# Rotary queries and keys of a retention mixer: turned by VectorE at PSUM eviction in place of permutation products on TensorE

## The chip, the cores and the metric

One core of one Trainium2 chip runs the whole program. The metric is the device time in microseconds (us) of one execution, the median over the runs shown. The engines are called as in the profile: PE (TensorE), PEld (its weight loads), DVE (VectorE), ACT (ScalarE), POOL (GpSimd) and SP (SyncE, which issues all DMAs here).

## The reference

Two decoder layers run over 256 prompt tokens and 8 x 8 sample tokens, 320 columns in all. Each layer projects the input x (1024 features) into the inputs of four token mixers: A (mLSTM), B (retention with rotary queries and keys), C (HGRN2) and D (a short gated convolution). Each mixer's result goes through its own projection, is gated by a sigmoid of a projection of x, and the sum goes through w_out, a layer norm, a squared-ReLU feed-forward of 4096 and a second layer norm. What the change touches is the rotation in mixer B:

```python
def _rope(x, pos):
    half = x.shape[-1] // 2
    inv = ROPE_BASE ** (-jnp.arange(half, dtype=jnp.float32) / half)
    ang = pos[:, None] * inv[None, :]
    cos = jnp.cos(ang)[None, :, None, :]
    sin = jnp.sin(ang)[None, :, None, :]
    x1, x2 = x[..., :half], x[..., half:]
    return jnp.concatenate([x1 * cos - x2 * sin, x1 * sin + x2 * cos], -1)
...
    qb = _rope(heads(q_b, H_B), pos)
    kb = _rope(heads(k_b, H_B), pos) * DH_B ** -0.5
    hB, Sr1 = _retention_chunked(qb, kb, heads(v_b, H_B), log_gamma, Sr0)
```

## The kernel before, in words

Features lie on the 128 partitions and the 320 tokens on the free axis. The dense work of a layer is cut into 181 slots (`slots_of_layer`, L68). A slot takes one weight tile of 128 x 1024 values (512 KB) and makes 24 products of 320 columns with it: each of its eight 128 x 128 blocks is split into a high and a low part, and `dense` (L1331 to L1335) multiplies high by high, high by low and low by high. A slot's tile goes through a ring of three buffers: SP loads `raw` (L550), ACT or DVE rounds it to `whi` (`split_hi`, L642 and L871, three slots ahead), POOL subtracts to get `wlo` (L621, two instructions a tile), and PE waits for each half of it.

A slot's result lies in one of three PSUM banks (`gps`). An engine empties it (`evict`: L645 for ACT, L891 for DVE) and counts up `tile_free` of that engine; `frees` (L138) says which engine, and `tile_bank` (L1337) makes PE wait for that count before it writes into the bank three tiles later. A copy such as a query or a key is one ACT instruction (L682). The gates and the sigmoid inputs pass between ACT and DVE in several instructions.

The slots of a layer run in this order (numbers within the layer): 0 to 44 are the inputs of C, D and A, 45 to 56 gates and projection of C, 57 to 60 the values vB, 61 to 64 the queries qB, 65 to 68 the keys kB, 69 to 72 gB, 73 to 84 gates (`gate`) and projection (`br`, two tiles a slot) of A, 85 to 96 those of D, 97 to 108 those of B, then w_out, up and down.

Beside the slots run the mixers, as stages. `schedule_of_layer` (L207) writes one fixed order for all engines: `chain` lists the stages, each with the slot from which it is due, and a stage is put behind a slot when it is due and when the planner's cost (`COST`, L198, in slots) of the stage ahead of it has passed. All engines walk through that one list. Each does its own phases of a stage in program order, and so an engine that waits in a phase also holds what stands behind it in its list: evictions, weight splits and later stages. `PHASES` (L169) names the phases of a stage, the engine of each and what it waits for; ("fin", -1, 1) is phase 1 of the stage fin of the head before.

Behind slots 57, 59, 63 and 65 stands a stage `conv` of one head of mixer D on DVE (L1141 to L1156, 9 instructions at SBUF operands). Around them stand the stages of mixer A: numA1 behind 58, finA1 behind 61, a_scoreA2 behind 62, numA2 behind 64, a_sqA2 behind 66, finA2 behind 67, a_scoreA3 behind 68, numA3 behind 70. On DVE, fin has a phase that updates the states (L1129 to L1140, phase 1) and one that normalises and gates the result (L1121 to L1127). The first PE phase of a_score (L1531) waits for phase 1 of fin of the head before. On SP, the store of a fin's states (L566 to L569) and that of the convolution's states (L574) stand in line ahead of the weight loads of later slots and wait for the DVE phase that makes their data.

Mixer B's head has five stages: `b_rope`, `b_score`, `num`, `b_mean`, `fin`. In b_rope, PE multiplies the query and the key by a permutation matrix that swaps the halves of the partitions (L1537, L1538, in f32), and DVE makes x * cos + swapped * sin in six instructions and the decayed sample queries in a seventh (L1098 to L1106). The four heads stand behind slots 75 to 98.

Of the kernel before, what the change touches and what calls it, by code (L numbers as in the profile page):

```python
# [17 lines left out]
ALU = mybir.AluOpType  # L18
# [6 lines left out]
P = 128  # L25
DEPTH, SEQ, NB, DS = 2, 256, 8, 8
# [111 lines left out]
def frees(tile):  # L138
    kind, a, _ = tile
    if kind == "vt":  # L140
        return "act"
    return "dve" if kind != "in" or a in ("fC", "qC", "gC", "gB", "xD") else "act"


def hi_engine(c):
# [15 lines left out]
def rounded(engine, n):  # L161
# [16 lines left out]
    "a_exp": (("act", BEFORE), ("dve", 0)),  # L178

    "a_score": (("pe", ("fin", -1, 1)), ("dve", 0), ("act", 0), ("dve", 2)),  # L180
    "b_rope": (("pe", ("fin", -1, 1)), ("dve", 0)),
    "b_score": (("pe", ("b_rope", 0, 1)), ("dve", 0)),

    "numC": (("pe", ("fin", -1, 2)), ("act", 0), ("pe", ("fin", -1, 1)), ("act", (2, ("fin", -1, 3))), ("dve", ("fin", -1, 0))),
    "numA": (("pe", (("a_score", 0, 1), ("fin", -1, 2))), ("act", 0), ("pe", ("a_score", 0, 3)), ("act", 2), ("dve", 3)),
    "a_sq": (("act", ("num", 0, 4)),),
    "numB": (("pe", (("b_rope", 0, 1), ("fin", -1, 2))), ("act", 0), ("pe", ("b_score", 0, 1)),
             ("act", (2, ("fin", -1, 3))), ("dve", ("fin", -1, 0))),
    "b_mean": (("pe", ("num", 0, 3)), ("dve", 0), ("act", 1)),

# [5 lines left out]
}  # L196

COST = {"c_log": 1, "c_first": 1, "c_level": 2, "c_last": 4, "a_gate": 1, "a_cum": 1, "a_row": 2, "a_exp": 1,  # L198
        "a_score": 2, "b_rope": 2, "b_score": 1, "numC": 1, "numA": 2, "a_sq": 1, "numB": 1, "b_mean": 1,
        "finC": 2, "finA": 1, "finB": 1}  # L200


# [4 lines left out]
def schedule_of_layer():  # L207

    index = {s: i for i, s in enumerate(SLOTS)}
    last = lambda kind: index[("in", kind, H - 1)]  # L210
    chain = [("c_log", "C", h, last("fC") + 1) for h in range(2)]
    chain += [("c_first", "C", h, last("qC") + 1) for h in range(H)]
    chain += [("c_level", "C", i, last("gC") + 2) for i in range(len(LEVELS) + 1)] + [("c_last", "C", 0, last("gC") + 1)]
    for h in range(H):
        chain += [("num", "C", h, 0), ("fin", "C", h, 0)]
    chain += [("a_gate", "A", 0, index[("in", "ifA", 0)] + 1), ("a_cum", "A", 0, 0), ("a_row", "A", 0, 0), ("a_exp", "A", 0, 0)]
    for h in range(H):
        chain += [("a_score", "A", h, 0), ("num", "A", h, 0), ("a_sq", "A", h, 0), ("fin", "A", h, 0)]
    for h in range(H):
        chain += [("b_rope", "B", h, last("gB") + 3), ("b_score", "B", h, 0), ("num", "B", h, 0),  # L220
                  ("b_mean", "B", h, 0), ("fin", "B", h, last("gB") + 1)]

    before = {index[("gate", "C", 0)]: "C", index[("br", "A", 0)]: "A", index[("br", "B", 0)]: "B"}

    beside = {index[("in", "vB", 0)] + i: ("mix", "conv", "D", h) for h, i in enumerate((0, 2, 6, 8))}
    beside.update({index[("gate", "D", h)]: ("mix", "d_split", "D", h) for h in range(2)})
    out, free_at = [], 0
    for i, slot in enumerate(SLOTS):
        if i in before:
            while any(c[1] == before[i] for c in chain):  # L230
                out.append(("mix", *chain.pop(0)[:3]))
        out.append(("slot", i))
        while chain and chain[0][3] <= i and free_at <= i:
            stage = chain.pop(0)
            out.append(("mix", *stage[:3]))
            name = stage[0] if stage[0] in COST else stage[0] + stage[1]
            free_at = max(free_at, i) + COST[name]
        if i in beside:
            out.append(beside[i])
    assert not chain  # L240
    return out
# [55 lines left out]
def last_tile_of(stage, n, h):  # L297

    if n == "D":
        return LTILES.index(("in", "bD", h) if stage == "conv" else ("br", "A", KD - 1))  # L300
    name = {"c_log": ("in", "fC", 2 * h + 1), "c_first": ("in", "qC", h), "a_gate": ("in", "ifA", 0),
            "a_score": ("in", "kA", h), "b_rope": ("in", "kB", h), "num": ("vt", "v" + n, h),
            "fin": ("in", {"C": "gC", "A": "oA", "B": "gB"}[n], h)}.get(stage)
    return None if name is None else LTILES.index(name)

# [47 lines left out]


HALF = KD // 2
TG = T + 2
SHIFT_DVE = 3
HEADS_PER_LAYER = 3 * H
# [2 lines left out]
def trunk(nc, w, x, cst, par, ifb, st, n0, m0, cb, y_out, sp_out, ss_out, n_out, m_out, c_out):  # L361
    with ExitStack() as ctx:
# [71 lines left out]
        def c_(name, rows=P):  # L434
            off, n = CONST_AT[name]
            return con[0:rows, off:off + n]
# [189 lines left out]
        def _(act):  # L626
# [18 lines left out]
            def evict(layer, i):  # L645
# [3 lines left out]
                bank = gps[g % BANKS]  # L649
                ps = bank[:, 0:T]  # L650
                t = tt[:, g % BANKS, :]
                if kind in ("br", "out", "down") or a == "xD":
                    return
                act.wait_ge(slot_done, layer * NSLOT + TILE_SLOT[i] + 1)
                free = tile_free["act"]
# [5 lines left out]
                elif kind == "up":  # L661
                    act.wait_ge(up_fixed, KF * layer + a + 1)
                    nc.scalar.activation(t, ps, ACT.Relu, bias=zg[:, g % BANKS, 1:2]).then_inc(act_part, 1)  # L663
                elif sigmoids(LTILES[i]):

                    if g >= BANKS and gates_before(g - BANKS + 1):
                        act.wait_ge(gate_ready, gates_before(g - BANKS + 1))
                    if kind == "gate":
                        j = KD * BRANCH[a] + b
                        link(nc.scalar.activation(t, ps, ACT.Abs, bias=prm[:, layer, PBG + j:PBG + j + 1]))  # L670
                    else:
                        link(nc.scalar.activation(t, ps, ACT.Abs))
                    link(nc.scalar.activation(t, t, ACT.Exp, scale=-1.0))
                    nc.scalar.activation(t, t, ACT.Ln, bias=1.0).then_inc(act_part, 1)  # L674
                elif a[0] == "v":
                    nc.scalar.activation(vf[:, b % 2, :], ps, ACT.Copy).then_inc(free, 1)
                elif a == "ifA":
                    nc.scalar.activation(iff_fm[:, :], bank[0:2 * H, 0:T], ACT.Identity,
                                         bias=bif[:, layer:layer + 1]).then_inc(free, 1)
                elif a in ("qA", "kA", "qB", "kB"):  # L680
                    dst = (q_of if a[0] == "q" else k_of)(a[1], b)
                    nc.scalar.activation(dst, ps, ACT.Copy, scale=KSCALE if a[0] == "k" else 1.0).then_inc(free, 1)  # L682
                else:
                    nc.scalar.activation(bd[:, b, :], ps, ACT.Copy).then_inc(free, 1)
# [156 lines left out]
        def _(dve):  # L841
# [49 lines left out]
            def evict(layer, i):  # L891
# [11 lines left out]
                if kind == "up":  # L903
# [4 lines left out]
                    if a == 0:  # L908
                        dve.wait_ge(ln_rstd, 2 * layer + 1)
                    V.tensor_tensor(ps, ps, rs[:, :], ALU.mult).then_inc(up_fixed, 1)  # L910
                if kind == "br" or a == "xD":
                    dve.wait_ge(slot_done, layer * NSLOT + TILE_SLOT[i] + 1)
                else:
                    act_parts[0] += 1
                    dve.wait_ge(act_part, act_parts[0])
# [11 lines left out]
                elif kind == "br":  # L927
# [8 lines left out]
                    link(V.tensor_tensor(ps, ps, mix[:, b, :], ALU.add))  # L936
                    link(V.tensor_copy(ah[:, b, :], ps))
                    V.tensor_tensor(al[:, b, :], ps, ah[:, b, :].bitcast(F32), ALU.subtract).then_inc(free, 1)  # L938
                elif a == "xD":
                    V.memset(ud[:, b, 0:2], 0.0)  # L940
                    V.tensor_tensor(ud[:, b, 2:2 + SEQ], ps[:, 0:SEQ], bd[:, b, 0:SEQ], ALU.mult)
# [81 lines left out]
            def phase(stage, n, h, k, layer, done):  # L1023
# [69 lines left out]
                elif stage == "a_score":  # L1093
# [1 line left out]
                    link(V.tensor_tensor(queries()[:, h, :, :], per_seq(xp[2][:, T:384]), per_seq(za[:, 0, h, SEQ:T]), ALU.mult))  # L1095
                    done(V.tensor_tensor(per_seq(qn[:, :]), queries()[:, h, :, :],
                                         n0s[:, layer, h, :].unsqueeze(2).to_broadcast([P, NB, DS]), ALU.mult))
                elif stage == "b_rope":  # L1098
                    for i in range(2):
                        V.tensor_tensor((sq, rs)[i][:, :], xp[i][:, 0:T], c_("sin"), ALU.mult)  # L1100
                        last = V.tensor_tensor(zc[:, i, h, :], zc[:, i, h, :], c_("cos"), ALU.mult)
                    link(last)
                    V.tensor_tensor(zc[:, 1, h, :], zc[:, 1, h, :], rs[:, :], ALU.add)
                    link(V.tensor_tensor(zc[:, 0, h, :], zc[:, 0, h, :], sq[:, :], ALU.add))
                    done(V.tensor_tensor(queries()[:, h, :, :], per_seq(zc[:, 0, h, SEQ:T]),
                                         per_seq(c_("inter")[:, h * NS:(h + 1) * NS]), ALU.mult))  # L1106
                elif stage == "b_score":
                    d = c_("dtab").rearrange("p (h c) -> p h c", h=H)[:, h, :]
                    V.tensor_tensor(pt[:, h, 0:256], xp[1][:, 0:256], d[:, 0:256], ALU.mult)
                    V.tensor_tensor(pt[:, h, 256:384], xp[1][:, 256:384], d[:, 0:128], ALU.mult)  # L1110
                    done(V.tensor_tensor(pt[0:NS, h, 384:SP4], xp[1][0:NS, 384:SP4], d[0:NS, 256:320], ALU.mult))
# [216 lines left out]
        def _(pe):  # L1328
# [165 lines left out]
            def phase(stage, n, h, k, layer, rows, done):  # L1494
# [36 lines left out]
                elif stage == "a_score":  # L1531
# [1 line left out]
                    M(xp[0][:, 0:SP4], idb[:, :], negb[:, :], start=False, stop=True, skip_group_check=True)  # L1533
                    scores(xp[1], n, h)
                    done(M(xp[2][:, 0:384], sel[:, h, :], topr[:, :], start=True, stop=True, skip_group_check=True))
                elif stage == "b_rope":
                    M(xp[0][:, 0:T], c_("perm"), zc[:, 0, h, :], start=True, stop=True)  # L1537
                    done(M(xp[1][:, 0:T], c_("perm"), zc[:, 1, h, :], start=True, stop=True))  # L1538
                elif stage == "b_score":
                    done(scores(xp[1], n, h))  # L1540
                elif stage == "num" and k == 0:
# [185 lines left out]
```

## Time and profile before

| | us |
|---|---|
| median of 3 runs | 1541.93 (1540.0 to 1542.19) |
| the profiled execution, its own time | 1540.52 |
| its span, first to last instruction | 1538.7 |
| PE busy | 1497.9 (97%) |
| PEld busy | 1447.1 (94%) |
| DVE busy | 989.6 (64%) |
| POOL busy | 961.7 (62%) |
| ACT busy | 665.3 (43%) |
| mean granted clock of PE | 0.993 of full speed |

The span is what the trace covers; the execution's time holds 1.8 us around it. A busy share is that of all instructions of an engine over the whole span. A matmul's duration in the records is longer than the distance at which matmuls follow each other, since they are pipelined; work on PE is therefore measured here from start to start.

### The profile page before, as it was taken

What the parts mean: (1) busy time and instruction counts of PE and PEld (TensorE: products, weight loads), DVE (VectorE), ACT (ScalarE), POOL (GpSimd) and SP (SyncE); (2) the same over time, 40 slices, a digit from 0 to 9 for tenths busy, and PEclk for the clock granted to TensorE, in tenths of its full rate; (3) what the DMA queues carried; (4) which work ended last, traced back from release to release, by engine and by line L of the source; (5) the groups of instructions that cost most, each with busy time, mean ns of one, the idle gap of its engine ahead of it and who ended that gap; (6) DMA issues with size and microseconds to landing.
All of it is one profiled execution on the core that took longest, in us unless ns stands there. A gap on an engine that the chain in (4) does not pass through costs nothing.

```text
span 1538.7 us, 26451 instructions
## 1 busy us (share of the span) xinstructions
PE 1497.9 (97%) x10298; PEld 1447.1 (94%) x10298; DVE 989.6 (64%) x1949; ACT 665.3 (43%) x1222; POOL 961.7 (62%) x749
## 2 busy tenths in 40 slices
PE   8999999999999999999899999999999999999996
PEld 7899999999999999999899998999999999999996
DVE  3974366777876777734448744567778677777344
ACT  5534444444444444433345354443444445444333
POOL 7666555555556667777766664555556566777774
PEclk9999999999999999999999999999999999999998
DMA  8343453444544444444434335443454354444452
GB/s 287 112 129 120 152 182 122 157 140 136 172 153 155 142 140 143 150 152 149 137 110 125 123 110 176 169 142 115 140 181 155 112 166 124 153 149 151 151 151 76
DMA packets 66260, 223.36 MB, mean 145 GB/s; under 512 B 8024, under 2 KB 12632, under 8 KB 66136
## 3 DMA queue, kind: packets, MB, share of 16 engines
q1 hardware_dynamic: 66136, 221.67, 45.1%
q8 instruction: 82, 1.34, 0.4%
q14 instruction: 42, 0.34, 0.1%
HBM read 206.07 MB, written 15.58 MB: 144 GB/s over the span
## 4 chain that ended last, share of the span: by engine, by line
PE 89%; DVE 6%; ACT 2%; issue 2%; DMA 1%; SPq 0%; DVEq 0%; ACTq 0%
PE gps L1333 26%; PE gps L1335 26%; PE gps L1334 25%; PE xp L1569 2%; PE xp L1513 1%; DMA raw<-in_w 1%; PE xp L1571 1%; PE xp L1474 1%; DVE zc L1028 1%; PE xp L1561 1%; PE xp L1484 1%; DVE whi L871 1%; PE gps L1463 1%; PE xp L1463 1%; PE xp L1492 0%
## 5 line engine op out<-in xcount | busy, mean ns | idle before, releaser
L621 POOL TENSOR_TENSOR wlo<-raw,whi 128x512 fp32r<-128x512 f32 x724 | 945.8, 1329 | 558.5 <-ACT whi L642 337.1
L1333 PE MATMUL gps<-xh,whi 128*128 128x320 f32 (+1 forms) x2000 | 640.4, 320 | 19.5 <-DVE xl L853 7.5
L1335 PE MATMUL gps<-xh,wlo 128*128 128x320 f32 (+1 forms) x2000 | 622.7, 311 | 0.0
L1334 PE MATMUL gps<-xl,whi 128*128 128x320 f32 (+1 forms) x2000 | 622.4, 311 | 0.0
L642 ACT ACTIVATE whi<-raw 128x1024 fp32r<-128x1024 f32 x258 | 272.4, 1056 | 353.0 <-PE gps L1335 282.5
L1333 PEld LDWEIGHTS gps<-xh,whi 128*128 128x128 f32 x2000 | 378.7, 189 | 27.8 <-POOL wlo L621 7.2
L1334 PEld LDWEIGHTS gps<-xl,whi 128*128 128x128 f32 x2000 | 380.3, 190 | 3.2
L1335 PEld LDWEIGHTS gps<-xh,wlo 128*128 128x128 f32 x2000 | 379.8, 190 | 0.0
L1333 PE MATMUL gps<-ah,whi 128*128 128x320 f32 x640 | 199.2, 311 | 0.5 <-DVE al L938 0.3
L1334 PE MATMUL gps<-al,whi 128*128 128x320 f32 x640 | 197.8, 309 | 0.0
L1335 PE MATMUL gps<-ah,wlo 128*128 128x320 f32 x640 | 197.7, 309 | 0.0
L871 DVE CAST whi<-raw 128x1024 fp32r<-128x1024 f32 x104 | 78.6, 756 | 95.0 <-PE gps L1335 59.4
L1333 PEld LDWEIGHTS gps<-ah,whi 128*128 128x128 f32 x640 | 120.1, 188 | 1.9 <-DVE al L938 1.6
L1334 PEld LDWEIGHTS gps<-al,whi 128*128 128x128 f32 x640 | 120.1, 188 | 0.3
L1335 PEld LDWEIGHTS gps<-ah,wlo 128*128 128x128 f32 x640 | 120.1, 188 | 0.0
L670 ACT ACTIVATE tt<-gps,prm 128x320 f32<-128x320 f32 x64 | 33.8, 528 | 130.9 <-PE gps L1335 130.9
L663 ACT ACTIVATE tt<-gps,zg 128x320 f32<-128x320 f32 x64 | 33.8, 529 | 130.7 <-DVE gps L910 130.7
L1333 PE MATMUL gps<-yh,whi 128*128 128x320 f32 x256 | 81.0, 316 | 5.0 <-DVE tt L926 3.0
L1334 PE MATMUL gps<-yl,whi 128*128 128x320 f32 x256 | 79.0, 309 | 0.0
L1335 PE MATMUL gps<-yh,wlo 128*128 128x320 f32 x256 | 79.0, 309 | 0.0
L918 DVE SCALAR_TENSOR_TENSOR gps<-gps,zg,tt 128x320 f32<-128x320 f32 x64 | 35.8, 559 | 42.0 <-ACT tt L663 42.0
L925 DVE TENSOR_SCALAR gps<-gps,prm 128x320 f32<-128x320 f32 x64 | 35.7, 557 | 33.1 <-ACT tt L674 33.0
(307 smaller groups left out, 1840.5 us busy)
## 6 DMA issues: line engine op xcount, KB each, us to landing
raw<-in_w SPq DMA_DIRECT2D x362, 512.0 KB, 3.5
s<-in_st SPq DMA_DIRECT2D x24, 512.0 KB, 4.7
out_ss<-s SPq DMA_DIRECT2D x24, 512.0 KB, 2.7
con<-in_cst SPq DMA_DIRECT2D x4, 462.0 KB, 5.5
out_sp<-pst SPq DMA_DIRECT2D x24, 64.0 KB, 2.6
mix<-in_x SPq DMA_DIRECT2D x4, 320.0 KB, 5.3
out_y<-mix SPq DMA_DIRECT2D x8, 160.0 KB, 1.9
ee<-in_cst SPq DMA_DIRECT2D x1, 224.0 KB, 4.8
```

Source lines behind the costliest of these rows:

```text
L621: nc.gpsimd.tensor_tensor(wlo[:, c % RING, half, :], raw[:, c % RING, half, :], whi[:, c % RING, half, :].bitcast(F32), ALU.subtract).then ...
L642: nc.scalar.activation(whi[:, c % RING, :, :], raw[:, c % RING, :, :], ACT.Copy).then_inc(hi_done["act"], 1)
L663: nc.scalar.activation(t, ps, ACT.Relu, bias=zg[:, g % BANKS, 1:2]).then_inc(act_part, 1)
L670: link(nc.scalar.activation(t, ps, ACT.Abs, bias=prm[:, layer, PBG + j:PBG + j + 1]))
L871: V.tensor_copy(whi[:, c % RING, :, :], raw[:, c % RING, :, :]).then_inc(hi_done["dve"], 1)
L918: link(V.scalar_tensor_tensor(out=ps, in0=ps, scalar=zg[:, g % BANKS, 1:2], in1=t, op0=ALU.add, op1=ALU.mult))
L925: link(V.tensor_scalar(ps, ps, prm[:, layer, PBG + j:PBG + j + 1], 0.0, ALU.add, ALU.min))
L1333: M(out, hi, xhi, start=start, stop=False)
L1334: M(out, hi, xlo, start=False, stop=False)
L1335: return M(out, lo, xhi, start=False, stop=stop)
L1463: last = nc.tensor.transpose(out_bank[0:n, i * P:(i + 1) * P], src[:, lo:lo + n], ident)
L1569: M(xp[1 + i][:, j * P:(j + 2) * P], kt[rows, 2, :], vm[rows, j:j + 2, :], start=True, stop=True, tile_position=(32 * i, 0), skip_group_ch ...
```

## The change

Queries and keys of mixer B are emptied from PSUM by DVE instead of ACT. DVE multiplies each half of the partitions by the sine table and writes the product to the other half of the buffer `tt`, multiplies the bank by the cosine table in place, and subtracts the one from the other into `zc`; the key's scale goes in as the scalar of these instructions. The stage b_rope goes, with its two products a head on PE and its DVE work; its seventh DVE instruction moves into b_score. b_score takes over b_rope's due slot and its planner cost of 2, and numB waits for b_score. By the planner's rule the stages of B then stand behind other slots: b_scoreB0, numB0, b_meanB0 and finB0 behind 75, 77, 78 and 79, those of head 1 behind 80, 82, 83 and 84, of head 2 behind 85, 87, 88 and 89, of head 3 behind 90, 92, 93 and 94 (the last fin stood behind 98). Nothing moves ahead of slot 75. No DMA and no buffer is added.

```diff
 def frees(tile):
...
-    return "dve" if kind != "in" or a in ("fC", "qC", "gC", "gB", "xD") else "act"
+    return "dve" if kind != "in" or a in ("fC", "qC", "gC", "gB", "xD", "qB", "kB") else "act"
...
-    "b_rope": (("pe", ("fin", -1, 1)), ("dve", 0)),
-    "b_score": (("pe", ("b_rope", 0, 1)), ("dve", 0)),
+    "b_score": (("pe", ("fin", -1, 1)), ("dve", 0)),
...
-    "numB": (("pe", (("b_rope", 0, 1), ("fin", -1, 2))), ("act", 0), ("pe", ("b_score", 0, 1)),
+    "numB": (("pe", (("b_score", 0, 1), ("fin", -1, 2))), ("act", 0), ("pe", ("b_score", 0, 1)),
...
-        "a_score": 2, "b_rope": 2, "b_score": 1, "numC": 1, "numA": 2, "a_sq": 1, "numB": 1, "b_mean": 1,
+        "a_score": 2, "b_score": 2, "numC": 1, "numA": 2, "a_sq": 1, "numB": 1, "b_mean": 1,
...
-        chain += [("b_rope", "B", h, last("gB") + 3), ("b_score", "B", h, 0), ("num", "B", h, 0),
+        chain += [("b_score", "B", h, last("gB") + 3), ("num", "B", h, 0),
                   ("b_mean", "B", h, 0), ("fin", "B", h, last("gB") + 1)]
...
# ACT, evict
-                elif a in ("qA", "kA", "qB", "kB"):
+                elif a in ("qA", "kA"):
...
# DVE, evict
-                if kind == "br" or a == "xD":
+                if kind == "br" or a in ("xD", "qB", "kB"):
                     dve.wait_ge(slot_done, layer * NSLOT + TILE_SLOT[i] + 1)
...
+                elif a in ("qB", "kB"):
+                    size = KSCALE if a == "kB" else 1.0
+                    for r in range(2):
+                        here, there = slice(HP * r, HP * (r + 1)), slice(HP * (1 - r), HP * (2 - r))
+                        last = V.scalar_tensor_tensor(out=t[there, :], in0=ps[here, :], scalar=size, in1=c_("sin")[here, :],
+                                                      op0=ALU.mult, op1=ALU.mult)
+                    link(last)
+                    link(V.scalar_tensor_tensor(out=ps, in0=ps, scalar=size, in1=c_("cos"), op0=ALU.mult, op1=ALU.mult))
+                    V.tensor_tensor(zc[:, int(a == "kB"), b, :], ps, t, ALU.subtract).then_inc(free, 1)
...
# DVE, phase
-                elif stage == "b_rope":
-                    for i in range(2):
-                        V.tensor_tensor((sq, rs)[i][:, :], xp[i][:, 0:T], c_("sin"), ALU.mult)
-                        last = V.tensor_tensor(zc[:, i, h, :], zc[:, i, h, :], c_("cos"), ALU.mult)
-                    link(last)
-                    V.tensor_tensor(zc[:, 1, h, :], zc[:, 1, h, :], rs[:, :], ALU.add)
-                    link(V.tensor_tensor(zc[:, 0, h, :], zc[:, 0, h, :], sq[:, :], ALU.add))
-                    done(V.tensor_tensor(queries()[:, h, :, :], per_seq(zc[:, 0, h, SEQ:T]),
-                                         per_seq(c_("inter")[:, h * NS:(h + 1) * NS]), ALU.mult))
                 elif stage == "b_score":
                     d = c_("dtab").rearrange("p (h c) -> p h c", h=H)[:, h, :]
+                    V.tensor_tensor(queries()[:, h, :, :], per_seq(zc[:, 0, h, SEQ:T]),
+                                    per_seq(c_("inter")[:, h * NS:(h + 1) * NS]), ALU.mult)
...
# PE, phase
-                elif stage == "b_rope":
-                    M(xp[0][:, 0:T], c_("perm"), zc[:, 0, h, :], start=True, stop=True)
-                    done(M(xp[1][:, 0:T], c_("perm"), zc[:, 1, h, :], start=True, stop=True))
```

## Rows read from the trace of the kernel before

**Rows 1.** The page: span, busy time and share of two engines.

```profile
span 1538.7 us, 26451 instructions
...
PE 1497.9 (97%) x10298; PEld 1447.1 (94%) x10298; DVE 989.6 (64%) x1949; ACT 665.3 (43%) x1222; POOL 961.7 (62%) x749
```

**Rows 2.** Timeline of PE, first b_rope: start us, length us, engine, line.

```profile
355.14 0.31 PE L1335 MATMUL gps<-xh,wlo 128*128 128x320 f32 x1
355.29 0.70 PE L1537 MATMUL xp<-zc,con 128*128 128x320 f32 x2
355.82 0.70 PE L1538 MATMUL xp<-zc,con 128*128 128x320 f32 x2
...
356.51 0.31 PE L1334 MATMUL gps<-xl,whi 128*128 128x320 f32 x1
```

**Rows 3.** Timeline of PE, slot 78 of the first layer; in brackets the idle time before.

```profile
364.90 0.42 PE L1333 MATMUL gps<-yh,whi 128*128 128x320 f32 x1 [0.41 <-DVE tt L926]
```

**Rows 4.** Groups by line and form: count, busy us, mean ns of one, idle before.

```profile
L931 DVE TENSOR_TENSOR gps<-gps,zc 128x320 f32<-128x320 f32 x48 | 24.0, 499 | 20.5 <-PE gps L1335 16.9 <-ACT zc L695 2.3
...
L949 DVE SCALAR_TENSOR_TENSOR tt<-gps,tt 128x320 f32<-128x320 f32 x32 | 15.5, 485 | 6.2 <-ACT tt L674 6.0
...
L1101 DVE TENSOR_TENSOR zc<-zc,con 128x320 f32<-128x320 f32 x16 | 13.0, 813 | 0.0
...
L888 DVE TENSOR_TENSOR zc<-gps,tt 128x320 f32<-128x320 f32 x24 | 11.6, 485 | 5.4 <-ACT tt L704 5.4
...
L682 ACT ACTIVATE zc<-gps 128x320 f32<-128x320 f32 x16 | 6.7, 419 | 0.0
...
L1100 DVE TENSOR_TENSOR rs<-xp,con 128x320 f32<-128x320 f32 x8 | 3.9, 481 | 0.0
```

**Rows 5.** Timeline of DVE, first layer, from a_scoreA2 to the state update of finA2.

```profile
296.75 0.15 DVE L1094 COPY dec<-xp 128x8 f32<-128x8 f32 x1
...
299.23 0.68 DVE L1020 TENSOR_TENSOR vm<-va,own 64x512 f32<-64x512 f32 x1
...
300.90 1.32 DVE L1152 SCALAR_TENSOR_TENSOR conv<-ud,prm,conv 128x64 f32<-128x64 f32 x1
...
303.58 0.27 DVE L1152 SCALAR_TENSOR_TENSOR conv<-ud,prm,conv 128x64 f32<-128x64 f32 x1
...
305.44 0.16 DVE L1156 COPY cou<-ud 128x16 f32<-128x16 f32 x1
307.17 0.49 DVE L1114 TENSOR_TENSOR sq<-sq,xp 128x320 f32<-128x320 f32 x1 [1.56 <-ACT sq L741]
...
309.88 0.49 DVE L1116 TENSOR_TENSOR hh<-xp,sq 128x320 f32<-128x320 f32 x1
...
315.94 0.16 DVE L1156 COPY cou<-ud 128x16 f32<-128x16 f32 x1
319.53 0.29 DVE L1130 COPY pst<-xp 128x128 f32<-128x128 f32 x1 [3.43 <-PE xp L1571]
...
320.07 2.15 DVE L1138 SCALAR_TENSOR_TENSOR s<-s,dec,xp 128x128 f32<-128x128 f32 x8
```

**Rows 6.** Timeline of PE, first product of a_scoreA3, in either layer.

```profile
322.89 0.36 PE L1532 MATMUL xp<-capr,sel 128*128 128x448 f32 x1
...
1086.31 0.36 PE L1532 MATMUL xp<-capr,sel 128*128 128x448 f32 x1
```

**Rows 7.** Timeline of POOL, beside the third convolution stage.

```profile
300.70 2.68 POOL L621 TENSOR_TENSOR wlo<-raw,whi 128x512 fp32r<-128x512 f32 x2 [2.72 <-ACT whi L642]
```

**Rows 8.** Timeline of SP's DMA issues behind the last convolution stage.

```profile
316.52 0.91 SPq L550 DMA_DIRECT2D raw<-in_w  x2
```

**Rows 9.** PE at the second layer's start, then stretches: length, busy of PE, PEld, DVE, ACT, POOL, granted clock, DMA.

```profile
769.86 0.60 PE L1333 MATMUL gps<-xh,whi 128*128 128x320 f32 x1 [6.20 <-DVE xl L1271]
...
765.00:766.00 1.00, 0.00 (x0) 0.00 (x0) 1.00 (x2) 0.37 (x1) 1.00 (x2) 0.77 0.00 0
...
775.00:776.00 1.00, 1.00 (x6) 1.00 (x5) 1.00 (x4) 0.60 (x2) 0.00 (x0) 0.61 0.67 274
```

More of the change, by code:

```diff
@@ L301, in last_tile_of @@
     name = {"c_log": ("in", "fC", 2 * h + 1), "c_first": ("in", "qC", h), "a_gate": ("in", "ifA", 0),
-            "a_score": ("in", "kA", h), "b_rope": ("in", "kB", h), "num": ("vt", "v" + n, h),
+            "a_score": ("in", "kA", h), "b_score": ("in", "kB", h), "num": ("vt", "v" + n, h),
             "fin": ("in", {"C": "gC", "A": "oA", "B": "gB"}[n], h)}.get(stage)
@@ L355 @@
 HALF = KD // 2
+HP = P // 2
 TG = T + 2
@@ L651, in evict @@
                 t = tt[:, g % BANKS, :]
-                if kind in ("br", "out", "down") or a == "xD":
+                if kind in ("br", "out", "down") or a in ("xD", "qB", "kB"):
                     return
```

## The prediction

> **What bounds the kernel now.** I read the page first: PE is busy 1497.9 of 1538.7 us, DVE 989.6 [rows 1]. So PE's own order of work sets the end: what leaves PE is gained in full if nothing makes PE wait, and a wait that the change puts on PE is paid in full. The timeline of PE gives the price of what goes, the groups by line the price of what comes to DVE, and the timelines of DVE and PE side by side over slots 61 to 69 show whether PE must wait. The waits of PE between 290 and 380 us hold one entry, of 0.41 us [rows 3]: PE does not wait for DVE at the keys and queries today.
>
> **What goes from PE.** Eight stages b_rope (4 heads, 2 layers). Dense products follow each other at 0.15 us (355.14 to the next start at 355.29 [rows 2]). From the last product before the first b_rope (355.14) to the second product behind it (356.51) is 1.37 us; without the stage it would be two steps, 0.30. One stage costs 1.07 us, eight cost 8.6 us. The 0.41 us at 364.90 [rows 3] is PE waiting for DVE's gate eviction right behind b_rope's DVE work; that work is gone, so I take the 0.4 back too. Together -9.0 us.
>
> **What goes from ACT.** 16 copies of 0.419 us [rows 4], 6.7 us. ACT has time to spare; I cost this at nothing, and ACT's order gets only earlier.
>
> **What comes to DVE.** 16 evictions of four instructions. No row shows a product that reads one half of the partitions and writes the other. The nearest have the same 320 columns and a PSUM input: 0.481 (PSUM times a table to SBUF, L1100), 0.485 (with an immediate scalar, L949), 0.499 (back into PSUM, L931), 0.485 (PSUM and tt into zc, L888) [rows 4]. One eviction: 2 x 0.48 + 0.50 + 0.485 and two links of 0.03 = 2.0 us. Bounds: 1.8 if neighbours overlap, 2.3 if crossing halves costs 0.15 on each of two products; I take 2.0, the plain sum of the rows. What b_rope did on DVE (products of 0.48 and 0.81 [rows 4]) is about as much, 3.5 us a head; so DVE's total hardly changes. It is moved, though, from slots 75 to 95, where DVE had room, to slots 61 to 68.
>
> The Trainium skill (VectorE: DVE Perf Modes, Two Vector instructions with no wait between them) says that an instruction starting in another quadrant of partitions than the one before waits until that one has finished. By it the two sine products don't overlap, as my plain sum has it; without it each eviction would be some 0.1 us shorter, and the wait below 0.5 us shorter. No run here shows it yet.
>
> **Where that work lands.** DVE walks its list in order, so I replay it from finA1's end at 296.8 in the first layer, with the pieces of [rows 5]: a_scoreA2 296.75 to 299.91, 3.2 us; conv of head 2 up to 305.60, 5.7; numA2 307.17 to 310.37, 3.2; conv of head 3 up to 316.10, 5.7; finA2's state update 319.53 to 322.22, 2.7. That is 20.5 us in a stretch of 25.4; the rest are two waits, 1.56 and 3.43. Into it come qB1, qB2, qB3, kB0, kB1 and kB2: 12.0 us (qB0 falls in a wait of DVE before finA1 and is free). 32.5 us of work from 296.8 ends at 329.3, and no input of it is late: PE and ACT have delivered each before DVE gets there.
>
> PE comes to a_scoreA3 at 322.89 [rows 6], and its first phase waits for exactly this state update. So at today's durations **PE would wait 6.4 us** there. This is the upper bound.
>
> Today's durations hold contention, however. L1152 takes 1.32 us for 64 columns [rows 5] while POOL's pair from 300.70 to 303.38 runs [rows 7]; the same instruction at 303.58, without POOL, takes 0.27 [rows 5]. Each conv has about three such instructions, some 3 us of its 5.7, a_scoreA2 one (0.8). Put later by the evictions, they meet POOL less: POOL has no work between slot 69's pair (ends 317.2) and slot 70's, whose load is issued only when conv of head 3 is over [rows 8]. Laying the shifted list beside POOL's pairs, I get a_scoreA2 2.4, conv 5.3, numA2 3.2, conv 3.9, update 2.7 = 17.5, with 12.0 = 29.5, end at 326.3 to 327. **I take a wait of 3.8 us a layer**, between 0 (all contention gone, 5 us less work and evictions of 1.8) and 6.4. The second layer has the same pattern 763.42 us later [rows 6], so 7.6 us in all.
>
> Other places that are late by this: a_scoreA3's wait lets DVE catch up. kB3 is evicted at about 332 to 333, and PE needs that bank at slot 71, about 339. Weight tiles 70 and 71, held in SP's queue behind conv of head 3 (issued 316.52 today [rows 8], some 3.5 us later then), are needed at 332 and 339 and take 3.6 us to land and 3.7 to split: not late. Tile 72, held behind finA2's update, is needed at 342 and ready by 339. I cost these at nothing; their cover is the wait itself, and with no wait they would be short by 1 us at most.
>
> **The stages of B** stand closer, but the spacing that matters (fin, one slot, the next head's first product) is as before, and DVE has 3.5 us less work a head there. Nothing gained or lost beyond the rows above.
>
> **The clock.** The trace has one pause of PE of that kind: 6.20 us before the second layer [rows 9]. The granted clock was 0.77 over the microsecond from 765, so it fell to half at about 765.5, 1.9 us into the pause (which began at 763.66), and came back at about 775.8 (0.61), 5.9 us after work resumed at 769.86. Half speed (1.2 of 2.4 GHz) over these 5.9 us costs 2.9 us. A pause of 3.8 us is longer than those 1.9 but shorter than 6.2; between 0 and 2.9 us a layer I take 1.5, so 3.0 us.
>
> **Sum:** -9.0 + 7.6 + 3.0 = **+1.6 us** on the profiled execution's 1540.5. The median of the runs is 1.4 us above that execution; the same difference on it gives **1543.5 us**. Two executions of this kernel differ by 2 us, so I call changes within 0.2% (3.1 us) the same.
>
> **Rivals.**
> 1. *DVE keeps up* (faster). The contention leaves with the shift, evictions overlap, and PE waits at most 1 us a layer, without a fall of the clock: -9.0 + 2 = -7 us, 1535. For it: 20.5 us of DVE work hold up to 7 us of contention. Against it: even with all of it gone, 13.5 + 12.0 = 25.5 us of work end at 322.3, just at PE's 322.89, and POOL is busy half of that stretch. Chance 0.2.
> 2. *The pause also costs the clock in full* (slower). The place is a_scoreA3 in each layer; it decides from a pause of 1.9 us on. -9.0 + 7.6 + 2 x 2.9 = +4.4 us, 1546.3; with the wait at its bound of 6.4 it is +9.6 us, 1551.5. For it: the row at 765 us. Against it: that pause followed 2.5 us of thin statistics products. Chance 0.33. The Trainium skill (TensorE: Matmul & The Clock Gate, What's actually happening) has the same in words: an idle array is put to half rate, and only sustained work brings it back.
> 3. *The rotation is no cheaper on DVE*, and only its place changes: true by my sum (32 against 28 us). It is no case of its own; it is why the stall appears.
>
> **Chances.** My forecast (wait of 3 to 5 us, clock partly lost, within 3.1 us of before) 0.45; rival 1 0.2; rival 2 0.33; 0.02 for things unseen on the slow side. So faster 0.20, same 0.45, slower 0.35. The range must reach from most of rival 1 to most of rival 2: 1536 (-6) to 1549 (+7).
>
> **What would show it.** In the trace after: PE idle before L1532's product of a_scoreA3 in both layers, released by DVE's state update L1138, 3 to 5 us; none of the products by the permutation; DVE evictions of 2.0 us each; the granted clock below 1.00 right behind that pause; PE busy about 8.6 us less at full clock; in the B stages no new idle time. I am wrong if PE doesn't idle there (then faster), if the evictions take other than 2.0 us, if PE idles at banks (L1333 released by DVE zc) instead, or if the clock stays at 1.00 through the pause (then -1.4 us and still the same).

## The result

| | us |
|---|---|
| changed kernel, median of 11 runs | 1545.53 (1543.39 to 1547.03) |
| kernel before, median of its 11 runs on the same chip (one of them took 5607.62) | 1540.0 |
| ratio | 1.0033 [1.0025, 1.0041] |
| changed kernel, the profiled execution's own time | 1544.45 (before 1540.52) |

The change costs about 5 us. It lies inside the range given, but on the slow side of the 0.2% that was called "the same". The time falls near the forecast of 1543.5; the difference does not: +1.6 us was forecast, +5.1 (by the ratio) to +5.5 (by the medians) measured, and +3.9 stand between the two profiled executions. Part of the nearness is luck: 1543.5 was built on a median of 3 runs, 1541.93, where 11 runs give 1540.0.

The page of the changed kernel, against [rows 1]:

```profile
span 1542.7 us, 26403 instructions
...
PE 1493.0 (97%) x10266; PEld 1442.7 (94%) x10266; DVE 994.1 (64%) x1965; ACT 660.0 (43%) x1206; POOL 961.1 (62%) x749
```

PE is busy 4.9 us less, DVE 4.5 us more, and the span is 4.0 us longer. So PE idles, or works at a lower clock (its instructions then count as busy for longer), by more than it saved. Where the idle time is, the timeline of PE says (start, length, line, and in brackets the idle time before with what ended it); in [rows 6] the same product has no bracket at all:

```profile
326.53 0.47 PE L1534 MATMUL xp<-capr,sel 128*128 128x448 f32 x1 [3.14 <-DVE s L1140]
...
338.56 0.43 PE L1494 MATMUL xp<-con,seen 128*128 128x64 f32 x2 [1.10 <-ACT seen L735]
...
394.52 0.43 PE L1494 MATMUL xp<-con,seen 128*128 128x64 f32 x2 [0.27 <-ACT seen L735]
...
1090.54 0.74 PE L1534 MATMUL xp<-capr,sel 128*128 128x448 f32 x1 [3.14 <-DVE s L1140]
```

The first and the last are a_scoreA3 in the two layers, released by the state update of finA2, as forecast. The other two were not forecast. The row at 394.52 repeats at 418.72 and 442.92 and at three places of the second layer. The wait of 0.41 in [rows 3] is gone, and so are all products by the permutation.

Both kernels run the same slots, so the start of the second product of each slot can be compared. After minus before, in us, as it grows along the program:

| stretch | layer 1 | layer 2 |
|---|---|---|
| up to slot 59 | +0.37 | |
| from slot 60 to 69, with a_scoreA3 | +3.37 | +4.95 |
| slots 70 and 71 (layer 1: the wait at numA3; layer 2: the clock) | +1.28 | +0.76 |
| slots 72 to 99, the stages of B | -3.25 | -2.79 |
| from slot 99 of layer 1 to slot 60 of layer 2 | -0.81 | |
| sum | | +3.88 |

The evictions, by line and form (count, busy us, mean ns of one):

```profile
L943 DVE SCALAR_TENSOR_TENSOR tt<-gps,con 64x320 f32<-64x320 f32 x32 | 15.6, 489 | 6.8 <-PE gps L1465 6.2
...
L946 DVE SCALAR_TENSOR_TENSOR gps<-gps,con 128x320 f32<-128x320 f32 x16 | 8.0, 499 | 0.5
L947 DVE TENSOR_TENSOR zc<-gps,tt 128x320 f32<-128x320 f32 x16 | 7.9, 491 | 0.6
```

And DVE's timeline over the stretch that was replayed, against [rows 5]:

```profile
297.22 0.99 DVE L943 SCALAR_TENSOR_TENSOR tt<-gps,con 64x320 f32<-64x320 f32 x2
298.25 0.50 DVE L946 SCALAR_TENSOR_TENSOR gps<-gps,con 128x320 f32<-128x320 f32 x1
298.78 0.49 DVE L947 TENSOR_TENSOR zc<-gps,tt 128x320 f32<-128x320 f32 x1
...
303.58 0.56 DVE L1150 TENSOR_SCALAR conv<-ud,prm 128x256 f32<-128x256 f32 x1
...
308.17 0.17 DVE L1158 COPY cou<-ud 128x16 f32<-128x16 f32 x1
...
315.53 0.88 DVE L1150 TENSOR_SCALAR conv<-ud,prm 128x256 f32<-128x256 f32 x1
...
319.55 0.17 DVE L1158 COPY cou<-ud 128x16 f32<-128x16 f32 x1
...
324.33 2.15 DVE L1140 SCALAR_TENSOR_TENSOR s<-s,dec,xp 128x128 f32<-128x128 f32 x8
```

An eviction runs from 297.22 to 299.27, 2.05 us (2.0 forecast). The conv of head 2 takes 4.8 us (303.58 to 308.34; 5.3 was taken), that of head 3 takes 4.2 (3.9 was taken). The update ends at 326.48, inside the 326.3 to 327 of the replay, and PE starts 0.05 us behind it.

The granted clock around the two equal pauses (length, then busy of PE, PEld, DVE, ACT, POOL, the clock, DMA):

```profile
328.00:329.00 1.00, 1.00 (x8) 0.95 (x7) 1.00 (x1) 0.48 (x2) 1.00 (x2) 1.00 0.95 328
1088.00:1089.00 1.00, 0.00 (x0) 0.00 (x0) 0.96 (x7) 1.00 (x2) 0.03 (x1) 1.00 0.52 209
1089.00:1090.00 1.00, 0.00 (x0) 0.00 (x0) 1.00 (x5) 0.97 (x3) 1.00 (x1) 0.80 0.00 0
...
1095.00:1096.00 1.00, 1.00 (x6) 1.00 (x5) 0.95 (x3) 0.00 (x0) 0.00 (x0) 0.50 0.06 25
1096.00:1097.00 1.00, 1.00 (x7) 1.00 (x6) 0.93 (x3) 0.00 (x0) 0.00 (x0) 0.79 0.59 74
```

In the first layer the clock stays at 1.00; in the second it is at half (1.2 of 2.4 GHz) until about 1096.5. The same pause, behind the same products, had two outcomes.

ACT's timeline shows the two waits that were not forecast:

```profile
336.55 0.47 ACT L704 ACTIVATE tt<-tt 128x320 f32<-128x320 f32 x1 [3.02 <-DVE tt L958]
...
338.25 0.26 ACT L735 ACTIVATE seen<-xp 128x128 f32<-128x128 f32 x1
...
392.41 0.53 ACT L670 ACTIVATE tt<-gps,prm 128x320 f32<-128x320 f32 x1 [1.64 <-PE gps L1337]
...
393.85 0.45 ACT L695 ACTIVATE zc<-tt 128x320 f32<-128x320 f32 x1
394.20 0.26 ACT L735 ACTIVATE seen<-xp 128x128 f32<-128x128 f32 x1
```

At 336.55 ACT has stood for 3.02 us for DVE, which comes late from kB3's eviction (331.15 to 333.20) to its part of a gB tile. Behind that wait stand three sigmoid instructions and then L735, for which PE's numA3 waits 1.10 us. At 392.41 ACT empties a gate slot of D in four instructions, 1.9 us, and L735 of numB stands behind them: in the new order numB of heads 1 to 3 stands behind slots 82, 87 and 92, and those are gate slots. From the last dense product before numB to the next one it is 2.70 us (392.06 to 394.76); before, 2.21 (396.73 to 398.94).

### The profile page after: what moved, and what is told of

It reads as the page before. It is cut to its first block, busy times and chain, and to the rows that moved or that the text cites. A ratio compares the mean times of both kernels' runs of the same rounds, so it can differ in the third digit from the quotient of the medians.

```text
span 1542.7 us, 26403 instructions
## 1 busy us (share of the span) xinstructions
PE 1493.0 (97%) x10266; PEld 1442.7 (94%) x10266; DVE 994.1 (64%) x1965; ACT 660.0 (43%) x1206; POOL 961.1 (62%) x749
## 4 chain that ended last, share of the span: by engine, by line
PE 84%; DVE 10%; ACT 2%; issue 2%; DMA 1%; POOL 0%; SPq 0%; ACTq 0%; DVEq 0%
PE gps L1335 25%; PE gps L1337 25%; PE gps L1336 25%; PE xp L1568 2%; PE xp L1515 1%; PE xp L1570 1%; DMA raw<-in_w 1%; DVE tt L943 1%; DVE s L1140 1%; DVE zc L1037 1%; PE xp L1560 1%; PE xp L1494 1%; PE gps L1465 1%; DVE whi L871 0%; PE xp L1476 0%
```

## The experiments

Each run is compared with runs of the kernel before in its own batch: their median is 1539.89 for the first four and 1539.62 for the last four.

**conv_early.** Theory: the loss is DVE work met by DVE work in slots 61 to 68, so with the convolution's stages out of it the pause goes, and with it the clock and numA3's wait. Rival: the evictions' own place is at fault. The changed kernel, with the four conv stages behind slots 32, 35, 38 and 41:

```diff
-    beside = {index[("in", "vB", 0)] + i: ("mix", "conv", "D", h) for h, i in enumerate((0, 2, 6, 8))}
+    beside = {index[("in", "qA", 0)] + i: ("mix", "conv", "D", h) for h, i in enumerate((0, 3, 6, 9))}
```

> The changed kernel with the four convolution stages of mixer D moved from behind slots 57, 59, 63 and 65 to behind slots 32, 35, 38 and 41, where DVE is idle. Theory 1 (the loss is DVE's backlog in slots 61 to 68): 11 us of DVE work leave the stretch before finA2, PE's waits of 3.1 us at a_scoreA3 and 1.1 us at numA3 vanish, the clock stays at full speed there, and the kernel is 6 to 7 us faster than the kernel before (ratio 0.9955 to 0.996). Theory 2 (the loss lies in the new places of mixer B's stages, or in the evictions themselves, which hold PSUM banks longer): the convolution is beside the point, the time stays within 1.5 us of the changed kernel, 4 to 5 us above the kernel before.

Measured: 1537.06, ratio 0.9981 [0.9972, 0.999] to 1539.89 of the kernel before: 2.8 us faster. Against the changed kernel the two profiles differ by -3.17 and -1.28 us at slots 69 and 71 of layer 1 and by -4.73 and -1.04 at slots 69 and 70 of layer 2: both waits are gone, and the second layer's clock loss with them. The gain over the kernel before is smaller than the 6 to 7 us expected. In the profiles it is 4.1 us, and a new wait took 1.8 of what is missing, in the timeline of PE (and again at 978.61, 0.81 us); that the median gains 1.3 us less than the profile is not explained.

```profile
217.61 0.36 PE L1524 MATMUL xp<-af,con 128*128 128x4 f32 x2 [0.89 <-DVE af L1069]
```

SP's timeline of this kernel shows a part of why:

```profile
200.32 0.33 SPq L575 DMA_DIRECT2D out_c<-cou  x1
...
201.17 0.91 SPq L550 DMA_DIRECT2D raw<-in_w  x2
```

In the kernel before, SP issued these tiles much earlier:

```profile
196.28 1.92 SPq L550 DMA_DIRECT2D raw<-in_w  x2
```

The store of the convolution's states stands in SP's queue ahead of the loads and waits for DVE, so they leave 4.9 us later. The timeline of DVE of conv_early then shows it waiting for a tile, and its small instruction for a_cum beside POOL's pair (214.92 to 217.44), where it takes 0.72 us, not 0.17 as before:

```profile
214.14 0.69 DVE L871 CAST whi<-raw 128x1024 fp32r<-128x1024 f32 x1 [2.08 <-DMA raw<-in_w]
...
216.74 0.72 DVE L1069 SCALAR_TENSOR_TENSOR af<-iff,af 128x12 f32<-128x12 f32 x1 [0.77 <-ACT af L725]
```

**before_conv_early**, the control: the same edit in the kernel before.

> The kernel before with the same move of the convolution stages: the control. PE does not wait for DVE in slots 57 to 68 before the change, so theory 1 expects nothing from the move alone: within 1 us of the kernel before (0.9995 to 1.0007). If it is faster by 3 us or more, what conv_early gains is not the backlog of the rotation.

Measured: 1542.34, ratio 1.0013 [1.0004, 1.0022], 2.4 us slower, where at most 1 us was expected. The move alone costs the wait at a_cum (0.80 us at 218.33, and 0.87 at 978.37 in the second layer) and gains nothing. So what conv_early wins over the changed kernel is not a gain that the convolution's place would have given anyway.

**old_places.** Theory: the 0.27 us waits and the longer gaps of B come only from numB's new neighbours. The changed kernel with an empty stage that keeps b_rope's place and cost in the planner, so that B's stages stand behind their old slots:

```diff
+    "b_rope": (),
...
-        "a_score": 2, "b_score": 2, "numC": 1, "numA": 2, "a_sq": 1, "numB": 1, "b_mean": 1,
+        "a_score": 2, "b_rope": 2, "b_score": 1, "numC": 1, "numA": 2, "a_sq": 1, "numB": 1, "b_mean": 1,
...
-        chain += [("b_score", "B", h, last("gB") + 3), ("num", "B", h, 0),
+        chain += [("b_rope", "B", h, last("gB") + 3), ("b_score", "B", h, 0), ("num", "B", h, 0),
```

> The changed kernel with mixer B's stages at the places of the kernel before (an empty stage keeps b_rope's place and planner cost). Theory 1: both waits of mixer A stay as they are; only the three waits a layer of L1494 on ACT's copy of the states' product (0.27 us each, 0.48 us with the restart) go, since numB stands behind projection slots again: 2.9 us faster than the changed kernel, 1.5 to 3 us slower than the kernel before. Theory 2 (new places): it is faster than the kernel before by 4 us or more.

Measured: 1543.24, ratio 1.0024 [1.0014, 1.0033]. The six waits of 0.27 us are gone. Against before, slots 72 to 99 now give 4.83 us in layer 1 and 4.34 in layer 2, instead of 3.25 and 2.79: four times 1.08 in each, and in layer 1 some 0.5 for the wait of [rows 3]. In these slots of the profiles that is 3.1 us. Over the whole execution less is left: 2.1 us between the profiles, since slots 1 to 18 of layer 1, where the two kernels do the same work, took 1.4 us longer in this execution, and 1.4 us between the ratios (0.0009), with intervals that overlap. So the size stands on these slots and on the next run.

This run also shows the first layer in its other outcome. The timeline of PE:

```profile
327.46 0.47 PE L1535 MATMUL xp<-capr,sel 128*128 128x448 f32 x1 [3.14 <-DVE s L1141]
```

And the windows behind it, columns as above:

```profile
327.00:328.00 1.00, 0.54 (x3) 0.41 (x4) 1.00 (x3) 0.57 (x1) 1.00 (x2) 1.00 0.00 0
328.00:329.00 1.00, 1.00 (x4) 0.82 (x3) 0.96 (x2) 0.00 (x0) 1.00 (x2) 0.50 0.77 315
```

The pause is again 3.14 us, but the clock falls right behind it. Slots 69 and 70 lose 4.92 us instead of 3.4, and numA3 has no wait: a PE at half speed reaches numA3 so much later that ACT is there first (longer_eviction, below, where the clock falls in layer 1 too, has no such wait either). In these traces a layer pays the clock or numA3's wait, 1.3 to 2.7 us, and the two don't add up.

**conv_early_old_places**, both edits at once.

> Both moves on the changed kernel. If the two causes are separate they add: 9 to 10 us faster than the kernel before (ratio 0.9935 to 0.9945), which is the 8.6 us of the eight stages of permutation products and the 0.4 us wait behind the first of them, with no new wait of PE in mixers A and B.

Measured: 1533.29, ratio 0.9958 [0.9945, 0.997], 6.6 us faster than before, and 3.8 us faster than conv_early in the same batch. That is the price of numB's new neighbours a second time, by the medians. The profiles show 2.3 us in slots 72 to 99: the 3.1 of old_places less 0.8, since a wait like that of [rows 3] stands in the second layer here (0.54 us at 1124.50). Expected were 9 to 10 us over the kernel before and no new wait; the wait at a_cum (0.88 and 0.84 us) is still there and explains 1.7 of what is missing.

**longer_eviction.** Theory: PE's pause at a_scoreA3 is a queue of DVE work, so more work in it makes the pause longer almost one for one. The changed kernel with one more subtraction in each eviction, whose result nobody uses:

```diff
+                    link(V.tensor_tensor(conv[:, :], ps, t, ALU.subtract))
                     V.tensor_tensor(zc[:, int(a == "kB"), b, :], ps, t, ALU.subtract).then_inc(free, 1)
```

> The changed kernel with one more 128x320 subtraction (0.49 us and a link, 0.52 us) in each eviction of a query or key; the result of the added one isn't used. Theory 1 (a queue on DVE: each microsecond of work ahead of finA2's state update is a microsecond of PE's wait at a_scoreA3): six evictions stand in that stretch, so PE's wait there grows from 3.14 to about 6.2 us in both layers, 6.2 us over the changed kernel, and the clock falls in both layers, up to 1.5 us each more: ratio to the kernel before 1.0075 to 1.010. Rival (PE's waits come from something of fixed size, a load or a wait of ACT): PE's waits stay as they are, at most 1 us over the changed kernel.

Measured: 1551.37, ratio 1.0075 [1.0063, 1.0088], 6 us slower than the change by the medians, 6.8 by the profiles (1.4 of them ahead of slot 57, where the kernels do the same work). Timeline of PE:

```profile
331.16 0.74 PE L1535 MATMUL xp<-capr,sel 128*128 128x448 f32 x1 [5.37 <-DVE s L1141]
...
1097.85 0.74 PE L1535 MATMUL xp<-capr,sel 128*128 128x448 f32 x1 [4.44 <-DVE s L1141]
```

Six subtractions of 0.49 us are 2.9 us; the pause grew by 2.23 and 1.30 us, and 0.4 us more went into a wait at slot 65. That the rest was taken up by contention that moved is likely, but not shown. And now the clock fell in both layers, to 0.50 from about 328 and 1096 on.

**late_turn.** Theory: PE gains 1.07 us a stage wherever DVE does the rotation. The kernel before, with b_rope's place kept, its products gone, and DVE crossing the halves from SBUF, eight instructions a head:

```diff
-    "b_rope": (("pe", ("fin", -1, 1)), ("dve", 0)),
-    "b_score": (("pe", ("b_rope", 0, 1)), ("dve", 0)),
+    "b_rope": (("dve", ("fin", -1, 3)),),
+    "b_score": (("pe", (("b_rope", 0, 0), ("fin", -1, 1))), ("dve", 0)),
...
-                        V.tensor_tensor((sq, rs)[i][:, :], xp[i][:, 0:T], c_("sin"), ALU.mult)
+                        for r in range(2):
+                            here, there = slice(64 * r, 64 * (r + 1)), slice(64 * (1 - r), 64 * (2 - r))
+                            last = V.tensor_tensor((sq, rs)[i][there, :], zc[here, i, h, :], c_("sin")[here, :], ALU.mult)
```

> The kernel before with the permutation products gone, the copies still on ACT, and the rotation on DVE at b_rope's old places behind slots 75 to 93: four half products from SBUF, two cosine products and two subtractions a head. The amount of DVE work is a little above the changed kernel's, only the place differs. Theory 1 (the place decides): no wait at a_scoreA3 or numA3, 7 to 9 us faster than the kernel before (ratio 0.994 to 0.9955). Against it: these products have two SBUF inputs and can take 1.3 us beside POOL, so a head can take 7 us in place of 3.5; if that makes PE wait at the gates' banks, some of it is given back (ratio up to 0.998).

Measured: 1550.63, ratio 1.0072 [1.006, 1.0085]: about 11 us slower, where a gain was expected. A plain miss. Each stage does give its 1.08 us back (slots 76, 82, 88, 94), and PE then loses more than that in b_score and behind it. The kernel before had almost no room there. Its timeline of DVE:

```profile
359.67 0.48 DVE L1100 TENSOR_TENSOR sq<-xp,con 128x320 f32<-128x320 f32 x1
...
363.03 0.22 DVE L1105 TENSOR_TENSOR qw<-zc,con 128x64 f32<-128x64 f32 x1
```

And its PE:

```profile
363.42 0.59 PE L1468 MATMUL xp<-zc 128*128 128x256 f32 x2
```

DVE's rotation ends at 363.25 and b_score starts at 363.42: 0.17 us between them. The timeline of DVE in late_turn:

```profile
359.35 2.20 DVE L1102 TENSOR_TENSOR sq<-zc,con 64x320 f32<-64x320 f32 x2
361.56 0.98 DVE L1102 TENSOR_TENSOR rs<-zc,con 64x320 f32<-64x320 f32 x2
...
364.44 0.22 DVE L1109 TENSOR_TENSOR qw<-zc,con 128x64 f32<-128x64 f32 x1
```

And its PE:

```profile
364.81 0.67 PE L1472 MATMUL xp<-zc 128*128 128x256 f32 x2 [2.07 <-DVE qw L1109]
366.32 0.45 PE L1337 MATMUL gps<-yh,whi 128*128 128x320 f32 x1 [0.36 <-DVE tt L926]
```

The rotation takes 5.3 us instead of 3.6 (359.35 to 364.66), PE comes 1 us sooner, and waits 2.07 us. The gate eviction queued behind the rotation makes it wait again. The waits of the other heads are 0.74, 1.88 and 0.74 us, each with 0.42 behind it. Behind head 0 the clock falls too, in both layers, for 3.4 us each; slot 79 is 1.5 us longer by it, 3.1 us of the 11. The windows, columns as above:

```profile
367.00:368.00 1.00, 1.00 (x6) 1.00 (x5) 0.93 (x3) 0.72 (x1) 1.00 (x2) 0.50 0.00 0
```

**no_permutation.** To see what PE's products are worth with no more work on DVE: the kernel before without them, and with b_rope's seven DVE instructions in place, the sine products reading another buffer. The rotation is left out, so queries and keys are not turned.

```diff
-    "b_rope": (("pe", ("fin", -1, 1)), ("dve", 0)),
+    "b_rope": (("dve", ("fin", -1, 3)),),
...
-                        V.tensor_tensor((sq, rs)[i][:, :], xp[i][:, 0:T], c_("sin"), ALU.mult)
+                        V.tensor_tensor((sq, rs)[i][:, :], hh[:, :], c_("sin"), ALU.mult)
...
-                elif stage == "b_rope":
-                    M(xp[0][:, 0:T], c_("perm"), zc[:, 0, h, :], start=True, stop=True)
-                    done(M(xp[1][:, 0:T], c_("perm"), zc[:, 1, h, :], start=True, stop=True))
```

> The kernel before without b_rope's products on PE; DVE's instructions stay, but multiply another SBUF tile by the sine, so that queries and keys are not turned. It prices the removal alone: 8 stages of 1.07 us and no new wait, 8.6 us faster than the kernel before (ratio 0.9940 to 0.9948). If it is under 7 us, the price of a stage was read too high.

Measured: 1538.84, ratio 0.9995 [0.9986, 1.0004]: nothing, where 8.6 us was the price of the products. That price was not read too high: each stage gives its 1.08 us here too (slots 76, 82, 88 and 94). PE's timeline:

```profile
363.65 0.67 PE L1468 MATMUL xp<-zc 128*128 128x256 f32 x2 [0.92 <-DVE qw L1105]
...
365.16 0.41 PE L1333 MATMUL gps<-yh,whi 128*128 128x320 f32 x1 [0.36 <-DVE tt L926]
```

In layer 1 head 0 pays its 1.08 us back in full behind slot 77, head 2 pays 1.5, heads 1 and 3 pay 0.3. Layer 2 is the same but for head 0, which pays 3.3 us: its waits are 1.13 and 0.36, and behind them the clock falls for 3.4 us (1.5 us at slot 79):

```profile
1128.00:1129.00 1.00, 1.00 (x6) 1.00 (x5) 0.97 (x3) 0.12 (x1) 1.00 (x2) 0.50 0.00 0
```

Part of it is that DVE's products now read SBUF and meet POOL (at 359.21, 0.80 us for one that took 0.48 from PSUM). The sign is clear all the same: at b_score PE was close to waiting for DVE, and the products by the permutation on PE covered DVE's rotation, which no wait of the kernel before showed. **The 9 us can be had only because DVE's work leaves that place too.**

**early_spread.** The version that follows from all this: conv_early_old_places with the conv stages behind 32, 34, 36 and 38, so that SP's store and DVE's work are over before a_cum.

```diff
-    beside = {index[("in", "qA", 0)] + i: ("mix", "conv", "D", h) for h, i in enumerate((0, 3, 6, 9))}
+    beside = {index[("in", "qA", 0)] + i: ("mix", "conv", "D", h) for h, i in enumerate((0, 2, 4, 6))}
```

> The changed kernel with mixer B's stages at their old places and the four convolution stages behind slots 32, 34, 36 and 38. Against conv_early_old_places, whose convolutions stood behind 32, 35, 38 and 41 and put a wait of 0.8 us a layer on PE at a_cum (released by DVE), the last convolution is three slots further from a_gate: that wait goes, and the kernel is 1.5 us faster than that one, 8 to 9 us faster than the kernel before (ratio 0.994 to 0.995).

Measured: 1532.51 (1532.05 to 1533.62), ratio 0.9954 [0.9942, 0.9966], 7.1 us faster than before and 13 faster than the change as made. The page:

```profile
span 1530.3 us, 26403 instructions
...
PE 1488.9 (97%) x10266; PEld 1439.4 (94%) x10266; DVE 997.9 (65%) x1965; ACT 660.7 (43%) x1206; POOL 961.6 (63%) x749
```

And the timeline of PE at a_scoreA3:

```profile
324.12 0.47 PE L1535 MATMUL xp<-capr,sel 128*128 128x448 f32 x1
```

No bracket: PE waits for nothing there, and from 290 to 465 us its list of waits is empty. Between the two profiled executions lie 8.4 us: slots 72 to 99 of the two layers give 9.0, and the rest of the program takes 0.6 back (slots 40 and 43 of layer 1, beside the new places of the convolution, come 0.6 us later). Against conv_early_old_places it is 0.8 us by the medians (1.5 was expected) and 1.8 by the profiles; their intervals overlap, and only the profile shows that the two waits at a_cum are gone.

## Why the prediction was right, and where it was not

- **What goes from PE** (-9.0): right in size, 1.08 us a stage and 0.48 for the wait of [rows 3], in old_places and early_spread. The reason given was not complete. "What leaves PE is gained in full if nothing makes PE wait" passed over b_score, where the rows of before show 0.17 us between DVE and PE. no_permutation and late_turn show that without DVE's share leaving too the gain would have been nothing, or a loss. PE's busy time fell by 4.9 us only, where "about 8.6 us less at full clock" was to show it; in conv_early_old_places, where the clock stays at 1.00 at a_scoreA3, it fell by 8.3.
- **Evictions**: 2.05 us against 2.0. The two half products take 0.99 together, two times 0.49: they don't overlap, as the Trainium skill has it (VectorE: DVE Perf Modes, Two Vector instructions with no wait between them). The trace agrees. By the estimate made beforehand, an overlap of some 0.1 us would have made the wait at a_scoreA3 about 0.5 us shorter.
- **The pause at a_scoreA3** (3.8 us a layer, bounds 0 and 6.4): 3.14 in the brackets, 3.37 between the slots. Right in place, releaser and mechanism, 0.4 us too long. Replaying DVE's list with the contention moved did this; today's durations alone gave 6.4. conv_early and longer_eviction move the pause the way a queue would, longer_eviction by less than one for one (2.23 and 1.30 us for 2.9). The load issued behind the last convolution stage left at 320.13, 3.6 us later than in [rows 8], as forecast, and nothing waited for it.
- **The clock** (1.5 us a layer): in the profile 0 in layer 1, and in layer 2 1.58 at slot 69 and 1.04 behind it, together 2.6, near the bound of 2.9 from [rows 9]. The mean was right, but it is no typical value: each layer pays about nothing or nearly all. Whether the clock also explains that the medians differ by 5.5 us and the profiles by 3.9 stays open: over its 11 runs the mean granted clock was 0.990 to 0.993, in the 26 runs of the kernel before in the next batch 0.993 to 0.996, but among the 11 runs the four at 0.993 are no faster (1544.39 to 1547.03) than the five at 0.990 (1544.10 to 1545.93). The Trainium skill (TensorE: Matmul & The Clock Gate, What's actually happening) has the idle array halved; the rows show that it was halved behind one pause of 3.14 us and not behind another.
- **"The trace has one pause of PE of that kind"** was a misreading: the kernel before has a shorter one, and the clock falls behind it for 3.4 us, from 58.98 on:

```profile
57.58 0.41 PE L1333 MATMUL gps<-xh,whi 128*128 128x320 f32 x1 [1.88 <-DVE zc L888]
...
59.00:60.00 1.00, 1.00 (x6) 1.00 (x5) 0.93 (x2) 0.94 (x4) 1.00 (x2) 0.50 0.00 0
```

- **"Other places that are late by this … I cost these at nothing"**: a miss of 1.28 us in layer 1. The banks and the tiles were looked at, and they were indeed not late. ACT's own list was not: it waits 3.02 us for DVE in a gB tile, and with it waits numA3.
- **"The stages of B … nothing gained or lost beyond the rows above"**: the step that failed most. It lost some 1.55 us a layer, 3.1 in all. The spacing between fin and the next head's first product was looked at, but not what stands ahead of numB's L735 in ACT's list behind its new slot. old_places gives it back.
- **Sum**: -9.1 for the removed work (8 x 1.08 and 0.48), +3.1 for numB's neighbours, +6.7 for the pauses, +1.3 for numA3, +2.6 for the clock is +4.6; +0.4 at slot 59, -0.3 at slot 71 of layer 2 and -0.8 between the layers, in work that the change does not touch, bring it to the +3.9 between the profiles. Against the forecast of +1.6 the two terms costed at nothing are +3.1 and +1.3, and the rest of the steps, -2.1 together, made the error smaller.
- **Rivals**: rival 1 (DVE keeps up) did not happen, but the convolution's new place brings it about: 1532.5, where it gave 1535. Rival 2 (clock in full) gave +4.4 us, near the measured +5; half of its mechanism happened, and the rest of the sum came from waits that it did not have. The chance of 0.45 for "within 0.2%" was too high by what was costed at nothing.

## What to carry to other kernels

When work moves from one engine to another, replay every in-order list that it is put into, and also those of the engines that wait for that list: the big wait was found by such a replay, the two small ones stood on ACT, which the change only relieved. When a stage's cost in a planner goes, its followers get new neighbours; look at what stands ahead of each of them on every engine, or keep the old places with an empty stage, as was worth 3.1 us here in the slots concerned and 3.8 by the medians of one pair of runs. And before counting work that leaves the bounding engine as a gain, look at how close its next supplier runs behind it: 0.17 us of room hid behind a list of waits that showed nothing.

## What was not expected of the hardware

- Equal pauses of PE of 3.14 us, behind the same dense products, left the granted clock at 1.00 once (layer 1 of the changed kernel) and brought it to 0.50 in the other three cases (its layer 2, for some 6.8 us, and both layers of old_places, for 3.4 us in layer 1). Pauses of 5.37 and 4.44 us brought it to 0.50 both times.
- Shorter pauses did it too, now and then. All ten traces have a pause of 1.88 us in front of slot 13, and one of 1.59 us a slot earlier, with some 4 us of work between them; the clock fell behind it in four of them (before, after, conv_early_old_places, no_permutation). Behind head 0 of late_turn (2.07 and 1.98 us, then 0.36) it fell in both layers, behind head 2 (1.88 and 1.89, then 0.42) in neither. The shortest case is layer 2 of no_permutation, 1.13 and then 0.36 us; in its layer 1, with 0.92 and 0.36, the clock stayed at 1.00.
- A slower PE can pay back: where the clock fell behind a_scoreA3, the wait of 1.1 us for ACT was gone, and in the four traces where it fell at slot 13, two waits of some 0.4 us behind slot 15 (72.89 and 77.10 in conv_early) are missing, so that those four gained back there all that they had lost.
- Two products of 64 partitions from SBUF, crossing the halves, took 0.98 us together in late_turn's second pair, and 2.20 us in its first, which ran beside POOL's pair (358.41 to 361.20). Those with one operand in PSUM took 0.489 us each as a mean over all 32 of the changed kernel, where POOL is busy 62% of the span.
